# A hybrid decoder layer on eight cores: normalised activations transposed by SBUF-to-SBUF DMAs

## What was changed

The eight PE transposes per tile and the ACT eviction are gone. After the v stores of stage `st`, SP issues four transposing DMAs, one per tile of stage `st + 1`, each from `hn` (256 KB, bf16) into its columns of `hnT`; for stage 0 they come after the first three weight loads. The semaphore of the landed transposes takes over what the PE transposes and evictions released: the projections' operand and the reuse of `hn`. The bank `ptr` stays, for the key transposes, at half the size.

```diff
-        s_tr = sem("tr")
-        s_hnT = sem("hnT")
+        s_hnT = [sem(f"hnT{i}") for i in range(2)]
...
+            def transposed(st, j):
+                n = 4 * st + j
+                e.wait_ge(s_hn, n + 1)
+                if st >= 2:
+                    e.wait_ge(s_pj, 32 * (st - 1))
+                e.dma_start(out=hnT[st % 2][:, :, j * 128:(j + 1) * 128], in_=hn[n % 2][:], transpose=True).then_inc(s_hnT[n % 2], 16)
+
-            for n in range(8):
+            for n in range(3):
+                weights(n)
+            for j in H4:
+                transposed(0, j)
+            for n in range(3, 8):
                 weights(n)
...
                     e.dma_start(out=v_d[n * 128:(n + 1) * 128, :], in_=vst[j % 2][:].rearrange("p c e -> p (c e)")).then_inc(s_vo[j % 2], 16)
+                if st + 1 < NST:
+                    for j in H4:
+                        transposed(st + 1, j)
                 if st + 2 < NST:
                     for j in H4:
                         e.wait_ge(s_hn, 4 * (st + 1) + j + 1)
...
-            def x_tr(st, j):
-                n = 4 * st + j
-                e.wait_ge(s_hn, n + 1)
-                bank("tr")
-                free["tr"] = (s_hnT, n + 1)
-                for dc in range(8):
-                    ins = e.transpose(out=ptr[:, dc * 128:(dc + 1) * 128], in_=hn[n % 2][:, dc * 128:(dc + 1) * 128], identity=identb[:])
-                ins.then_inc(s_tr, 1)
...
-                e.wait_ge(s_hnT, 4 * st + 4)
+                for b in range(2):
+                    e.wait_ge(s_hnT[b], 32 * (st + 1))
...
                     proj(st, "G", h, (s_SG, 4 * st + h + 1))
-                    if more:
-                        x_tr(st + 1, h)
...
-            def x_evict(st, j):
-                e.wait_ge(s_tr, 4 * st + j + 1)
-                if st >= 2:
-                    e.wait_ge(s_pj, 32 * (st - 1))
-                e.activation(out=hnT[st % 2][:, :, j * 128:(j + 1) * 128], in_=ptr[:].rearrange("p (c t) -> p c t", t=128), func=AF.Copy).then_inc(s_hnT, 1)
...
                     gate_h(st, h)
-                    if more:
-                        x_evict(st + 1, h)
...
             def x_square(st, j):
...
-                    e.wait_ge(s_tr, 4 * st)
+                    e.wait_ge(s_hnT[j % 2], 32 * st)
...
             def x_norm(st, j):
                 n = 4 * st + j
                 e.wait_ge(s_rstd, st + 1)
                 if j >= 2:
-                    e.wait_ge(s_tr, n - 1)
+                    e.wait_ge(s_hnT[n % 2], 16 * (n // 2))
```

More of the change, by code:

```diff
@@ L163, in build @@
         pp = [ps(f"pp{i}", [128, 512], F32) for i in range(3)]
-        ptr = ps("ptr", [128, 1024], BF16)
+        ptr = ps("ptr", [128, 512], BF16)
         pa = ps("pa", [128, 512], F32)
@@ L526, in pe_p @@
             e.wait_ge(s_con, 2)
-            for j in H4:
-                x_tr(0, j)
             for st in range(NST):
-                more = st + 1 < NST
-                e.wait_ge(s_hnT, 4 * st + 4)
+                for b in range(2):
+                    e.wait_ge(s_hnT[b], 32 * (st + 1))
                 for h in H4:
@@ L692, in act_p @@
             e.activation(out=lnA[:], in_=lbA[:], func=AF.Ln).then_inc(s_lnA, 1)
-            for j in H4:
-                x_evict(0, j)
             e.wait_ge(s_tab, 9)
```

## The program it belongs to

```python
hn = x * rsqrt(mean(x * x, -1) + eps) * mix_norm_w      # [4096, 1024]
proj = hn @ w_in                                        # [1024, 4096] weights
aq, ak, av, ag, hq, hf, hi, hg = split(proj, 8)         # 512 columns each
y_attn = head_rmsnorm(dilated_attention(rot(aq), rot(ak), av)) * silu(ag)
y_hgrn = head_rmsnorm(hgrn2_scan(silu(hq), hf, hi)) * silu(hg)
x = x + concat(y_attn, y_hgrn) @ w_out
return rmsnorm(x, final_norm_w)
```

## The kernel as it stood

| | |
|---|---|
| time, median of 3 runs | 1208.1 us (1207.08 to 1208.26) |
| profiled execution, its own time | 1216.08 us |
| span of its slowest core (core 6) | 1214.3 us |
| PE busy / PEld busy | 958.7 us (79%) / 490.9 us (40%) |
| DVE / ACT / POOL busy | 606.6 (50%) / 613.4 (51%) / 462.2 us (38%) |
| DMA, mean of the span | 121 GB/s, 147.44 MB, SP's queue 41.0% of 16 engines |
| chain that ended last | PE 40%, DVE 14%, DMA 14%, issue 13%, ACT 8%, POOL 6%, SP's queue 2% |

### One profiled run, no edit

One profiled execution on the slowest core, in us unless ns is written; L12 is line 12 of the kernel. 1 busy time (PEld: TensorE's weight loads), 2 busy tenths in 40 slices (PEclk: granted clock), 3 DMA queues, 4 the chain that ended last, 5 costly groups with the idle time before them and its releaser, 6 DMA issues.

```text
span 1214.3 us, 20510 instructions; the slowest of 8 cores (1194.2 to 1214.3 us)
## 1 busy us (share of the span) xinstructions
PE 958.7 (79%) x5723; PEld 490.9 (40%) x5792; DVE 606.6 (50%) x952; ACT 613.4 (51%) x960; POOL 462.2 (38%) x534
## 2 busy tenths in 40 slices
PE   2646688888979889888798937778788888869886
PEld 1213334434434344343443414444455455534332
DVE  4275336445265363553625415574564463546665
ACT  2232443554445445554455426677668667644433
POOL 4555332503413334133241506556746546530000
PEclk9868899999999999999999968777758778689998
DMA  6744411412404214133121265643662461047997
GB/s 201 248 152 142 137 57 36 144 31 68 124 27 127 52 50 132 34 113 71 34 81 35 77 160 137 153 108 110 177 170 89 120 149 44 10 148 248 307 289 265
DMA packets 126764, 147.44 MB, mean 121 GB/s; under 512 B 67392, under 2 KB 100800, under 8 KB 126144
## 3 DMA queue, kind: packets, MB, share of 16 engines
q1 hardware_dynamic: 126656, 146.13, 41.0%
HBM read 103.89 MB, written 42.21 MB: 120 GB/s over the span
## 4 chain that ended last, share of the span: by engine, by line
PE 40%; DVE 14%; DMA 14%; issue 13%; ACT 8%; POOL 6%; SPq 2%; DVEq 1%; ACTq 0%; POOLq 0%
PE pp L463 16%; PE pO L1288 5%; PE pp L461 4%; PE psc L1269 4%; DMA zt<-x 4%; DMA wst<-w_in 3%; DMA yh_scr<-yh 2%; PE pc L1495 2%; PE pc L1497 2%; DVE Y1b L1389 2%; POOL P L1431 2%; DVE CUM L812 2%; POOL P L1433 2%; ACT P L1317 2%; PE pa L492 1%
## 5 line engine op out<-in xcount | busy, mean ns | idle before, releaser
L1269 PE MATMUL psc<-qTb,kTb 64*128 64x128 bf16 (+1 forms) x936 | 123.2, 370 | 30.6 <-ACTq L743 17.8
L1317 ACT ACTIVATE P<-psc 128x1024 bf16<-128x1024 f32 (+2 forms) x128 | 118.4, 952 | 52.9 <-PE psc L1269 52.6
L1288 PE MATMUL pO<-P,V 128*128 128x128 bf16 (+1 forms) x752 | 112.5, 313 | 29.8 <-POOL P L1433 24.7
L970 POOL TENSOR_SCALAR stB<-stS,gt 128x128 bf16<-128x128 f32 x96 | 63.1, 672 | 187.2 <-DVE stS L871 187.2
L1431 POOL TENSOR_SCALAR_AFFINE_SELECT P<-P 128x512 bf16<-128x512 bf16 x128 | 89.1, 696 | 65.5 <-ACT P L1317 65.3
L812 DVE TENSOR_TENSOR_SCAN CUM<-RST,CUM 128x512 f32<-128x512 f32 x32 | 39.2, 1226 | 138.6 <-ACT CUM L646 138.6
L1288 PEld LDWEIGHTS pO<-P,V 128*128 128x128 bf16 x752 | 75.2, 126 | 68.5 <-issue 65.9
L1380 DVE TENSOR_TENSOR accF<-pO,acc 128x1024 f32<-128x1024 f32 x32 | 39.1, 1223 | 115.0 <-PE pO L1288 115.0
L978 POOL TENSOR_TENSOR yh<-Y,SG 128x512 bf16<-128x512 f32 x32 | 43.8, 1379 | 112.1 <-ACT SG L614 58.1
L461 PE MATMUL pp<-W_V,hnT 128*128 128x512 bf16 x251 | 59.3, 387 | 29.0 <-DVE Vt L797 28.0
L1495 PE MATMUL pc<-WO,yT 128*128 128x512 bf16 x250 | 67.0, 389 | 15.7 <-DMA yhl<-yh_scr 15.5
(11 more groups left out here) (146 smaller groups left out, 1952.2 us busy)
## 6 DMA issues: line engine op xcount, KB each, us to landing
xt<-x SPq DMA_DIRECT2D x32, 512.0 KB, 5.3
wst<-w_in SPq DMA_DIRECT2D x32, 512.0 KB, 4.9
zt<-x SPq DMA_DIRECT2D x32, 512.0 KB, 8.6
out<-zt SPq DMA_DIRECT2D x32, 512.0 KB, 5.6
V<-v_scr SPq DMA_DIRECT2D x16, 768.0 KB, 7.9
v_scr<-vst SPq DMA_DIRECT2D x32, 192.0 KB, 2.3
qk_scr<-qst SPq DMA_DIRECT2D x32, 128.0 KB, 1.9
qk_scr<-kst SPq DMA_DIRECT2D x32, 128.0 KB, 1.9
```

Of the source, the lines that this page charges most:

```text
L970: e.tensor_scalar(out=stB[i % 2][:, c, :], in0=src, scalar1=gt[:, h, c:c + 1], scalar2=None, op0=ALU.mult).then_inc(s_stB, 1)
L1269: ins = e.matmul(out=t[:, hh, col:col + w], lhsT=kTb[s % 2][hp, ks], rhs=qTb[s % 2][hp, qs], start=True, stop=True)
L1288: ins = e.matmul(out=pO[G % 2][:, hh, oc], lhsT=vb[:, hh * 64:hh * 64 + 128], rhs=prob(gp)[:, hh, col:col + w], start=g in opens and n_ == ...
L1317: e.activation(out=cols_of(prob(g)[:], g), in_=cols_of(psc[ring_of_unit[g] % 2][:], g), func=AF.Exp, scale=0.125).then_inc(s_exp, 1)
```

## Expected

The prediction took the chain through the one in-order SP queue, which ends each projection stage, as the bound. About 8 us at six boundaries, 48 us, plus about 12 us gave 1208 + 60 = 1268 us, range 1222 to 1350.

## On the chip

The edit cost 4.1% of the run time.

The changed kernel takes 1258.5 us (median), the kernel before 1208.2 us beside it: the ratio is 1.0413, 95% interval 1.0389 to 1.0437. The profiled executions are 1256.06 us here and 1216.08 us before, so the spans of the two slowest cores (1254.2 and 1214.3 us) show some 10 us less of the difference than the medians do. It arises in the first phase: the last matmul of its last projections starts at 703.5 us before and at 749.7 us after, 46 us later, on these two cores. On the mean of all eight cores it starts 44.3 us later and the span grows by 42.7 us, so the two later phases add nothing. Runs disturbed by a lower clock on one die are left out of all ratios, but count in the medians.

A forecast was written before the change was run, and what follows sets the result against it.

The forecast's parts named there:

- PE and ACT work taken out ends in a wait: Projection stages: some 4 us of ACT and 3 us of PE saved per stage end up in the wait before 476.03.
- A transpose takes 3 to 5 us, issue included: Four transposing DMAs on SP ahead of all x loads: 3 to 5 us each, bounded by a 512 KB load's 5.3 us.
- The fourth normalised tile comes 1 to 2 us later: Stage end: third and fourth norms wait for the first two transposes, so the fourth tile comes 1 to 2 us after 464.87.
- Two more loads cost about 4.6 us and the transposes 2 us: Ahead of the first yh store on SP: about 8 us per boundary, 48 us at six boundaries with x loads.
- About 12 us for the start and the last boundary: The kernel's start and the last stage boundary: about 12 us added to the 48 us of the six boundaries.
- The rival, 1195 us if the loads were drained before yh is needed: Stage ends: transposes land in 2 us, 2 to 3 us of PE per stage kept, about 1195 us; faster given 0.08.

## Afterwards

### Why the prediction was right

The main cause of the 50 us is the place of the next x loads in SP's queue. The transposes were put ahead of these loads, the loads (four of 512 KB) therefore all come after the fourth normalised tile, and the first yh store, for which POOL, the sg stores, ACT's gates (its evictions of a stage's last four projections) and PE's banks wait, has to pass behind 2 MB of them. It is shown from both sides: bunching the loads in the kernel with PE transposes, with nothing else changed, made it 2.8% slower (1246.6 against 1212.5 us), and moving the loads behind the yh and the first two sg stores in the changed kernel brought it from 1258.5 to 1202.3 us with the transposing DMAs untouched.

Part of the loss is paid at the stage end itself and part behind it. From a stage's last av eviction (the attention values) to the eviction of its third gate the chain grew from 18.9 to 23.7 us on average (six ends with loads, all eight cores), 4.8 us each and 29 us in all. The six stretches between these stage ends grew by 13.9 us in all, from 358.4 to 372.3 us, and there the first projections after each wait ran at the lower clock.

The prediction was 1268 us, from 1222 to 1350, with slower as the likely outcome; 1258.5 us was measured. The direction, the path and the main cost were right; that the number came so near is in part luck, since two terms were too high and one was missing. Step by step:

- *PE and ACT work taken out ends in a wait.* Right for the changed kernel. ACT and PE lost the evictions and the transposes (32.6 us of ACT, 21.6 us of PE), yet PE's wait for the gates went from 5.6 to 56.1 us. Where the loads came late, the saving was kept, but spent elsewhere: on a remaining wait of 11.8 us, on projections at the lower clock, and on a first projection that began at 32.5 instead of 29.4 us on the mean of the cores. So both ways to transpose took the same time (1202.3 and 1203.4 us).
- *A transpose takes 3 to 5 us, issue included.* Slightly high: the median from issue to landing is 2.8 us, and SP is held about 1.2 us by each. The Trainium skill's page "DMA: Bandwidth & Descriptors", section "Latency and other measured facts", gives a transposing DMA 261 GB/s with a non-contiguous middle dimension, from which an estimate for 256 KB would be 1.0 us. The trace's 2.8 us, counted from issue to landing, is longer than this estimate.
- *The fourth normalised tile comes 1 to 2 us later.* Wrong, though it costs the forecast little: on average the tile was done 7.1 us after the last av eviction, 0.5 us sooner than with PE transposes (7.6). DVE's wait for landed transposes (12.5 us in the run) took the place of its wait for PE (19.6 us).
- *Two more loads cost about 4.6 us and the transposes 2 us, with the later tile some 8 us per stage end, 48 us for six.* The two costs were about right, the sum too high. Bunching the loads in the kernel with PE transposes made the first yh store's issue 1.7 us later and the wait for its landing 2.6 us longer, 4.2 us for the loads; the fourth transpose's issue added some 1.6 us. The tile came sooner instead of later, and the rest of the way to the third gate took 0.6 us less, so 4.8 us were left of the 8. ACT's wait before the third gate did grow by 8.0 us (4.6 to 12.7 us, slowest cores), but some 3 us of this is time of evictions that it no longer does.
- *About 12 us for the start and the last boundary.* Too high. On the mean of the cores the first projection began 2.8 us later (29.6 and 32.4 us), and the last stage end, which has no loads, grew by 1.9 us (15.2 to 17.1 us): under 5 us together.
- *A term that was missing: the clock.* After 10.32 us without matmuls PE's granted clock was 0.50, and the next two projections took 3.57 and 2.76 us instead of 1.89. The busy time of the F and Q projections, which open each stage, rose by 11 to 14 us (61.6 to 67.4 and 63.8 to 71.9 us; eleven records of the first 61.6 us are missing). This agrees with the 13.9 us by which the stretches between the stage ends grew. So the sum's 48 and 12 us were in fact about 29 and 5 us, and some 14 us that it did not have made up half of the difference.
- *The rival, 1195 us if the loads were drained before yh is needed.* Its mechanism is real: with the loads moved the changed kernel took 1202.3 us. But this needs the loads to move, and the kernel with PE transposes gained as much from it (1203.4 us); the order as changed made the drain later, not earlier.

What stays open is how the order could be mended with the loads kept early. With the loads in two pairs between the transposes the changed kernel took 1249.3 us, so spreading them gives back only 9 us: the store landed sooner, but was issued no sooner, since the fourth transpose, now behind two loads, held SP for 2.1 us instead of 1.2. What held it no run here shows. Nor did any run issue the stores from another engine's queue, so it is not shown how much of the late landing is the order in the one queue and how much the loads' traffic itself.

### What to carry to other kernels

Before work is moved onto a DMA queue, ask what already stands behind it in that queue, and what waits for that; transfers of 2.8 us paid for themselves where no load stood near, and cost 50 us where they pushed four loads together in front of a small store that everything waited for. Bulk prefetches belong behind the small stores that release buffers: the idle time of another engine may pay for their delay, as DVE's did here (its wait for x grew by 45.7 us while the kernel became faster). Work taken from engines shows up as gain only if the wait that ends the stage is released by it.

### What the runs showed of the hardware

A transposing DMA of 256 KB within SBUF landed 2.8 us after its issue, and its issue held SP for 1.2 us, where the four loads bunched in the kernel with PE transposes are issued at some 0.4 us each (485.30 to 487.14). Transposes ahead of loads hardly slow the loads' issue: four load issues right behind them took 1.9 us (median of 48 stage ends; 3.87 us at the one shown, the longest), and 1.8 us without any transposes. A transpose behind two loads did hold SP longer, 2.1 us at the median; the cause is not shown.

A store behind loads in the same queue lands late: the median yh store of the changed kernel took 2.0 us, those behind four loads 6.05 and 6.29 us, and the first yh store with only transposes right ahead 2.0 to 4.2 us (six ends, slowest core). This agrees with the Trainium skill's page "DMA: Bandwidth & Descriptors", section "Queues, rings and completion order", which says that each DMA engine takes up the descriptors of a ring in their order.

The clock is a second price of a wait: 10.32 us of idle PE were followed by a stretch at 0.50, 1.2 GHz, and cost about 2.5 us more in the first two projections. A wait of 3.81 us, in the kernel with PE transposes and bunched loads, was followed by the same clock, and its first projection took the same 3.57 us.
